# A hybrid decoder layer on eight cores: the second MLP weight converted on chip at first use, and other weight conversions paced differently

### What does this kernel compute?

```python
h = rmsnorm(x, norm1_w); z = h @ w_in
q, k, v, xr, yr, ga, gr = jnp.split(z, split_points, axis=-1)
o_attn = moba_attention(rmsnorm(q), rmsnorm(k), v, rel_bias)   # 8 heads of 64, top-3 blocks of 256
o_rnn  = rg_lru(conv1d4(xr)) * gelu(yr)                        # 1024 channels, scan over the sequence
x = x + (sigmoid(ga) * (o_attn @ w_proj_attn) + sigmoid(gr) * (o_rnn @ w_proj_rnn)) @ w_out
x = x + square(relu(rmsnorm(x, norm2_w) @ w_ff1)) @ w_ff2      # w_ff1 1024 x 4096, w_ff2 4096 x 1024
```

### What was edited?

The eight casts of the second MLP weight (w_2) go. In its place round 0 loads each of the eight 128 x 4096 float32 blocks in four pieces of 512 KB through the SyncE queue into two staging buffers, converts each piece on VectorE into the weight slot, and stores the slot as the bf16 image that rounds 1 to 7 read. The two staging buffers lie on slots 4 and 5 of the K and V rings, so these rings have four slots in place of six until round 0 has ended. The first two blocks are taken within the first MLP product (before its tiles 20 and 26), the others one ahead of each tile of the second. The remaining 22 casts get other markers: four still early in the opening, four after the odd heads of chunk 0, eight after the heads of chunk 1, none in the third stage, and the last six, of the first MLP weight, after the gated tiles of round 0. The float32 w_2 is no longer padded on the host, and the scheduler's cost model gets a lower rate for the GpSimd queue and charges overlap to both queues.

```diff
--- before.py
+++ after.py
@@ -208,13 +208,15 @@
                 if dsem is not None:
                     free[e] = st + cost
                     if e == 'gpsimd':
-                        xfer = nb / 319.0
+                        xfer = nb / 245.0
                     else:
                         xfer = nb / 400.0 + 1.9 * nb / self.run.get(i, 2048)
                     t0 = max(st + cost, dma_pipe[e])
                     o_ = 'sync' if e == 'gpsimd' else 'gpsimd'
                     ov = max(0.0, min(dma_pipe[o_] - t0, xfer))
                     dma_pipe[e] = t0 + xfer + ov
+                    if ov > 0.0:
+                        dma_pipe[o_] += ov
                     finish[i] = t0 + xfer + ov + 2000.0
                 else:
                     fam = self.fam[i]
@@ -451,7 +453,7 @@
     wgat_d = dt_in("w_gat", [8, 128, 7, 520])
     wout_d = dt_in("w_o", [2, 128, 8, 520])
     w1_d = dt_in("w_1", [8, 128, 8, 520])
-    w2_d = dt_in("w_2", [8, 128, 8, 520])
+    w2_d = dt_in("w_2", [8, 128, 4096])
     nw_d = dt_in("nw_col", [128, 16])
     qk_d = dt_in("qk_col", [128, 2])
     relb_d = dt_in("rel_bias", [32, NH])
@@ -583,8 +585,12 @@
         PT = [AR.alloc([1024], BF16) for _ in range(NPT)]
         hk = AR.at(pt0, [8, 256], BF16)
         NG = 6
+        kg0 = (AR.off + 63) // 64 * 64
         kg = [AR.alloc([1024], BF16) for _ in range(NG)]
         vg = [AR.alloc([1024], BF16) for _ in range(NG)]
+        cst = [AR.at(kg0 + 8 * K, [1024], F32), AR.at(kg0 + 20 * K, [1024], F32)]
+        cstk = [['kg4', 'kg5'], ['vg4', 'vg5']]
+        ring = [4]
         NQ = 4
         qb = [AR.alloc([CH], BF16) for _ in range(NQ)]
         oT = [AR.alloc([CH], BF16) for _ in range(2)]
@@ -639,6 +645,18 @@
             wused[nm] = i
             dma('sync', ws[i][:, 0:n_], img, 'ld_ws%d' % i, ['im_' + nm], ['ws%d' % i])
             return i
+
+        cctr = [0]
+
+        def take_conv(nm, src, img):
+            i = wfree.pop(0)
+            wused[nm] = i
+            for pc in range(4):
+                b_ = cctr[0] % 2
+                cctr[0] += 1
+                dma('sync', cst[b_], src[:, pc * 1024:(pc + 1) * 1024], 'cv%d' % b_, [], cstk[b_])
+                op('vector', 'tensor_copy', cstk[b_], ['ws%d' % i], out=ws[i][:, pc * 1024:(pc + 1) * 1024], in_=cst[b_])
+            dma('sync', img, ws[i], 'ci%d' % i, ['ws%d' % i], ['im_' + nm])
 
         def done(nm):
             wfree.append(wused.pop(nm))
@@ -718,7 +736,7 @@
         dma('gpsimd', scr_k[:, 64:80, :], cE_d, 'c4', ['wrow'], ['kE'])
 
         casts = []
-        for src, img, nm, n_ in ((wrnn_d, img_rnn, 'rnn', 4), (wgat_d, img_gat, 'gat', 8), (wout_d, img_o, 'o', 2), (w1_d, img_1, 'w1_', 8), (w2_d, img_2, 'w2_', 8)):
+        for src, img, nm, n_ in ((wrnn_d, img_rnn, 'rnn', 4), (wgat_d, img_gat, 'gat', 8), (wout_d, img_o, 'o', 2), (w1_d, img_1, 'w1_', 8)):
             for i in range(n_):
                 casts.append((nm + str(i), src[i][:, :, 0:512], img[i].rearrange("p (a b) -> p a b", b=512)))
 
@@ -919,7 +937,7 @@
             for t in sorted(x_[0] for x_ in u['g']):
                 g_ = t // 8
                 if g_ not in sl:
-                    s_ = sl[g_] = gnext[0] % NG
+                    s_ = sl[g_] = gnext[0] % ring[0]
                     gnext[0] += 1
                     a_, b_ = g_ * 1024, min((g_ + 1) * 1024, (c + 1) * CH)
                     dma('sync', kg[s_][0:80, 0:b_ - a_], scr_k[h][:, a_:b_], 'lk%d' % s_, ['kE'] + ['dk%d_%d' % (i, h % 2) for i in range(a_ // CH, b_ // CH)], ['kg%d' % s_])
@@ -1143,7 +1161,7 @@
                 for _ in range(4):
                     cast_next('kf0')
             if 4 <= i_ < 8:
-                cast_next('fe0_%d' % (i_ - 4))
+                pass
             if i_ == 8:
                 flip()
         while nx:
@@ -1159,7 +1177,7 @@
             al = []
             for h in range(NH):
                 al += ATT(c, h)
-                if h >= (2, 0, 0)[c]:
+                if (h % 2 or c) and (h or c) and c < 2:
                     al.append((0.01, lambda c=c, h=h: cast_next('att%d_%d' % (c, h - 1) if h else 'att%d_7' % (c - 1))))
             nm = FE_norm(c + 2) + [(0.5, lambda c=c: FE_apply(c + 2))] if c < 2 else []
             if c == 0:
@@ -1190,6 +1208,8 @@
             G = []
             for m in range(8):
                 G.append((6.1, lambda m=m: gating(j, m)))
+                if j == 0 and True:
+                    G.append((0.01, lambda m=m: cast_next('gm0_%d' % m)))
                 G += fn_[2 * m:2 * m + 2] if m < 7 else fn_[14:]
             L += G
             if cn < NCH:
@@ -1203,8 +1223,17 @@
             L += side[0:nf] + [(2.5, norm_stat), (0.5, FEC_apply)]
             side = side[nf:]
             run(att_upto((j + W2F) / 7.0), L)
-            M = [(1.75, lambda f=f: mlp1(j, f)) for f in range(32)] + [(7.0, lambda m=m: mlp2(j, m)) for m in range(8)]
+            M = []
+            conv = [('w2_%d' % g, w2_d[g], img_2[g]) for g in range(8)] if j == 0 else []
+            for f in range(32):
+                if f in (20, 26):
+                    M += [(0.01, lambda x_=x_: take_conv(*x_)) for x_ in conv[f // 26:f // 26 + 1]]
+                M.append((1.75, lambda f=f: mlp1(j, f)))
+            for m in range(8):
+                M += [(0.01, lambda x_=x_: take_conv(*x_)) for x_ in conv[2 + m:3 + m]]
+                M.append((7.0, lambda m=m: mlp2(j, m)))
             run(att_upto((j + 1) / 7.0), M, side)
+            ring[0] = NG
             if not units:
                 flush()
         assert not casts
@@ -1243,7 +1272,7 @@
     shared["pvec"] = np.ascontiguousarray(pv.reshape(128, 88))
     shared["w_rg_a"] = f(inputs["w_rg_a"][0])
     shared["w_rg_i"] = f(inputs["w_rg_i"][0])
-    for nm in ("w_rnn", "w_gat", "w_o", "w_1", "w_2"):
+    for nm in ("w_rnn", "w_gat", "w_o", "w_1"):
         w = shared[nm].reshape(shared[nm].shape[0], 128, -1, 512)
         shared[nm] = f(np.pad(w, ((0, 0), (0, 0), (0, 0), (0, 8))))
     shared.update(_host_consts())
```

### What did one profiled run look like?

The page is one execution under the profiler, slowest core; times in us unless marked ns, Lnnn a source line. Parts: engine busy times, 40 slices in busy tenths (PEclk is TensorE's granted clock), DMA queues, the critical chain, the costliest instruction groups (busy, mean ns, idle before and its releaser), DMA issues.

```text
span 2701.9 us, 38257 instructions; the slowest of 8 cores (2670.6 to 2701.9 us)
## 1 busy us (share of the span) xinstructions
PE 2410.2 (89%) x11141; PEld 1091.7 (40%) x11366; DVE 1113.9 (41%) x1974; ACT 1578.5 (58%) x2303; POOL 472.0 (17%) x368
## 2 busy tenths in 40 slices
PE   4554756699999999999999999999999999999989
PEld 1222322244444444444444444444444444444434
DVE  4444523144453644354443544254324432543231
ACT  2446744464776567755785467676667755775330
POOL 2111110111122111211222012122111202220210
PEclk8777877899999999999999999999999999999999
DMA  8989899975565665666566565553656365535543
GB/s 222 158 155 192 141 151 196 181 237 173 183 204 193 190 201 170 216 196 220 168 200 200 158 203 175 197 187 137 195 192 208 118 197 197 190 118 169 190 167 135
DMA packets 173322, 491.74 MB, mean 182 GB/s; under 512 B 19277, under 2 KB 82277, under 8 KB 144944
## 3 DMA queue, kind: packets, MB, share of 16 engines
q1 hardware_dynamic: 140368, 456.75, 54.2%
q0 software_dynamic: 32752, 32.52, 10.2%
HBM read 453.81 MB, written 97.52 MB: 204 GB/s over the span
## 4 chain that ended last, share of the span: by engine, by line
PE 76%; DMA 13%; SPq 4%; ACT 3%; issue 2%; DVE 1%; POOL 1%; ACTq 0%; DVEq 0%; POOLq 0%
PE bank L537 76%; SPq L543 4%; DMA scr_v<-arena 2%; ACT arena L537 2%; DMA arena<-scr_q 2%; DMA img_rnn<-w_rnn 2%; DMA scr_q<-arena 1%; DVE arena L537 1%; DMA arena<-scr_k 1%; DMA arena<-scr_v 1%; ACT L537 1%; DMA arena<-w_rg_i 1%; DMA arena<-scr_h 1%; DMA arena<-w_rg_a 1%; POOL arena L537 1%
## 5 line engine op out<-in xcount | busy, mean ns | idle before, releaser
L537 PE MATMUL bank<-arena 128*128 128x512 bf16 (+6 forms) x11141 | 2410.2, 374 | 288.4 <-DVE arena L537 66.9
L537 PEld LDWEIGHTS bank<-arena 128*128 128x128 bf16 (+2 forms) x11366 | 1091.7, 99 | 1606.4 <-issue 465.7
L537 ACT ACTIVATE arena<-bank 128x1024 bf16<-128x1024 f32 (+3 forms) x1040 | 795.9, 792 | 590.5 <-PE bank L537 570.4
L537 POOL TENSOR_TENSOR arena<-arena 128x512 bf16<-128x512 f32 (+1 forms) x253 | 312.6, 1237 | 1384.1 <-ACT arena L537 782.7
L537 ACT ACTIVATE arena<-arena 128x512 f32<-128x512 f32 (+2 forms) x722 | 415.5, 599 | 135.2 <-DVE arena L537 84.0
L537 DVE TENSOR_TENSOR arena<-arena 128x512 bf16<-128x512 f32 (+3 forms) x359 | 236.3, 670 | 277.5 <-ACT arena L537 268.8
L537 DVE TENSOR_TENSOR arena<-bank,arena 128x512 f32<-128x512 f32 (+3 forms) x218 | 138.3, 638 | 494.7 <-PE bank L537 339.2
L537 DVE SCALAR_TENSOR_TENSOR arena<-arena 128x512 f32<-128x512 f32 (+2 forms) x385 | 279.8, 753 | 119.6 <-ACT arena L537 108.5
L537 DVE SCALAR_TENSOR_TENSOR arena<-arena,bank 128x512 f32<-128x512 f32 x256 | 175.2, 685 | 365.9 <-PE bank L537 249.8
L537 ACT ACTIVATE arena<-bank,arena 128x512 f32<-128x512 f32 x256 | 169.9, 686 | 168.1 <-PE bank L537 136.0
L537 POOL TENSOR_SCALAR arena<-arena 128x512 f32<-128x512 f32 x64 | 122.7, 1919 | 498.1 <-ACT arena L537 487.9
(11 more groups left out here) (25 smaller groups left out, 61.3 us busy)
## 6 DMA issues: line engine op xcount, KB each, us to landing
arena<-img SPq DMA_DIRECT2D x128, 1024.0 KB, 5.8
arena<-img_gat SPq DMA_DIRECT2D x64, 896.0 KB, 6.0
arena<-img_rnn SPq DMA_DIRECT2D x32, 1024.0 KB, 6.0
arena<-scr_v SPq DMA_DIRECT2D x128, 256.0 KB, 5.5
arena<-xT SPq DMA_DIRECT2D x15, 2048.0 KB, 11.8
arena<-scr_k SPq DMA_DIRECT2D x128, 160.0 KB, 5.2
img<-w POOLq DMA_DIRECT2D x16, 1024.0 KB, 60.3
arena<-img_o SPq DMA_DIRECT2D x16, 1024.0 KB, 5.2
```

Of the source, the lines that this page charges most:

```text
L537: return getattr(e, meth)(**a_)
```

### What were the times without the change?

| | |
|---|---|
| time, median of 3 | 2698.44 us (2694.18 to 2703.61) |
| the profiled execution | 2703.7 us; span of its slowest core 2701.9 us |
| spans of the eight cores | 2670.6 to 2701.9 us |
| TensorE matmul busy | 2410.2 us, 89% of the span |
| VectorE, ScalarE, GpSimd busy | 1113.9, 1578.5, 472.0 us |
| bytes moved by DMA | 491.74 MB, 182 GB/s on average |
| HBM | 453.81 MB read, 97.52 MB written |

### Faster or slower?

Run time went down by 3.1%.

The changed kernel takes 2616.82 us (median; 2607.91 to 2618.26) against 2697.02 us before, a ratio of 0.9692 with a 95% interval of 0.9664 to 0.9721: 80 us less by the medians and 83 by the ratio. In some executions the cores of one die ran longer at a lower granted clock; ratios here are of mean times of the other executions. The profiled execution took 2607.91 us, its slowest core 2606.2 us.

What follows compares the result with a forecast made beforehand. The prediction took the opening to be bounded by DMA and the rest by TensorE. It took 100 us off the opening and charged 20 us in round 0: 2698 - 100 + 20 = 2618 us, range 2570 to 2680 us.

Steps and rivals of the forecast that it cites:

- the eight casts of w_2: Opening: removing these eight casts, at 9.2 us each, frees 74 us of engine time where the DMA engines are full.
- The six moved casts: Opening: six casts moved into round 0's gating take 55 us of engine time out of the full stretch.
- most of them would fit into free DMA time of round 0: Round 0: some 350 us with over 40% of DMA free, so most of the moved casts and float32 pieces fit.
- The discount on the opening: Opening: of 129 us of engine time only 100 us is taken, for store and reload chains, ScalarE and fewer ring slots.
- The 20 us for round 0: Round 0, second half of the MLP: late float32 pieces hold up VectorE and then TensorE, charged at 20 us.
- The sum: Whole kernel: 2698 us less 100 for the opening plus 20 for round 0 gives 2618 us.
- The strongest way to the other side: Round 0: 32 pieces landing after 17.5 us, two at a time, give back 150 us, about 2750 us; slower 0.07.
- Two lengths that it worked with: Round 0: second MLP product taken as some 130 us, the round as some 350 us.
- The size of the conversion's traffic: Round 0: float32 pieces bring 16.8 MB more than the image loads they replace, 56 us of engine time.

### Why was the prediction right?

It forecast 2618 us, and 2617 was measured. The direction and the mechanism hold. That the number came within 1 us is luck: two of its sizes were off in opposite ways.

- **The main cause.** The opening was bound by full DMA engines (a share of 0.95 over the first 577 us, with TensorE idle for over a third of them), and the eight casts of w_2 were a part of what filled them. Two variants of the changed kernel that convert nothing on chip, one with the eight casts in the opening and one without any preparation of w_2, differ by 2.75% of the time before, 74 us (68 in the mean span of the eight cores). The prediction had counted 74 us of engine time for them, eight at 9.2 us.
- **The six moved casts** were counted at 55 us off the opening. With the old markers put back the output projections of round 0 began 56 us later, some 50 when counted at equal numbers of matmuls, so the term was about right. That most of them would fit into free DMA time of round 0 was right only in part: at the first output tile, where both kernels have done the same number of matmuls, 33 us are left, and the whole kernel with the old markers is 27 us slower.
- **The discount on the opening** was the term that was mis-sized. The prediction took 129 us of engine time and trusted 100 of it, for the chains of stores and reloads. The output projections began 126 us earlier, about 120 at equal numbers of matmuls, and the engine time up to there fell by 129 us. Some 26 us of this came by a way that the sum did not name: the same 1514 recorded matmuls took 319 in place of 345 us, at a granted clock of 0.88 in place of 0.80. With the old scheduler model and the old markers the discount would have been apt: leaving the w_2 casts out of the kernel before gave 57 of 74 us.
- **The 20 us for round 0.** The conversion alone cost some 13 us in the second MLP product at equal numbers of matmuls, 13 in the mean span of the cores, and 22 in the slowest core (0.9692 against 0.9609 without any preparation of w_2; the two intervals come within 0.0023 of each other). So the charge was about right for the conversion, but some 17 us that went beside the moved casts, up to the first output tile, were not charged.
- **The sum.** In the two profiled executions the lead at equal numbers of matmuls is about 120 us after the opening, 103 at the first output tile, 89 at the last one of round 0, and 96 at the end: the opening gave some 20 us more than forecast, and round 0 took back some 31 in place of 20. These two executions lie farther apart than the medians (2703.7 and 2607.9 us against 2697 and 2617), and it is the medians' 80 that meets 100 - 20.
- **The strongest way to the other side**, pieces that land after 17.5 us each and give back 150 us against a second MLP product of some 130, did not come: the pieces landed after 7.8 us in the median. VectorE did stand before them, for 28.6 us. Two lengths that it worked with stand in no row: the second product took 87 us before, not 130, and a round some 298 us, from the last output tile of round 0 to that of round 1, not 350.
- **The size of the conversion's traffic** was right: 56 us of engine time estimated from the bytes, 52 in the shares of the stretches.
- **Not in the prediction:** the scheduler's new cost model, without any cast moved, is worth 11 us (ratio 0.9960). From there the variants go, in turn, by 21 us for the new markers with six casts moved (and the smaller K and V rings, which no run separated), 74 for the eight casts, and 22 back for the conversion. In the mean spans these steps are 6, 28, 68 and 13 us. That they add up to the whole is no check, since each is the difference of neighbours.
- **Left open:** the moved place alone does not explain the result. With w_2 prepared by the same casts in round 0 behind tiles of the first MLP product, the opening was as short, but the kernel took 2646 us, 29 more than with the conversion. That variant also puts the work earlier in the round than the conversion does, so how much of the 29 us is the costlier cast (83 against 52 us of engine time) and how much the place was not separated.

### What carries over to other kernels?

Where the DMA engines are full, price a preparation step in engine time (share of its queue times the stretch, by the number of transfers). Here 74 us of engine time came back as 68 to 74 us under the new order of instructions, and as 57 under the old one. Work moved to another stage is not free because that stage has DMA to spare on average: look at the few tens of microseconds into which it falls, and at the loads and stores that stand beside it. Where a scheduler orders the instructions, compare stretches at equal counts of work: a stretch between two stores that grew from 13 to 35 us held two and a half times the matmuls. Converting at first use spares the reload of what the cast has just written, and it can be spread behind the tiles that use it; here it took 52 us of engine time in place of 83.

### What did the runs show of the hardware?

- A DMA that casts 2 MB of float32 in HBM into 1 MB of bf16 in HBM cost some 9.2 us of 16 engines in the opening of the kernel before (the queue's share, 44.7% of 620 us, over 30 casts; it holds 2 MB of other transfers too), and some 10 us in round 0 (83 us for eight). It landed after 60 us in the median in the kernel before:

```profile
img<-w POOLq DMA_DIRECT2D x16, 1024.0 KB, 60.3
```

  Beside such casts a 1 MB load of another queue landed after 32 us in the median, and after 8.5 in the same part of a program without casts there.
- VectorE's conversions of 128 x 1024 from float32 to bf16 within SBUF, in the page's group of the kernel after (busy us in total, mean ns | idle before them, and what ended it; the 32 of w_2 and six of the opening):

```profile
L539 DVE CAST arena<-arena 128x1024 bf16<-128x1024 f32 x38 | 29.6, 781 | 34.9 <-DMA arena<-w 28.6
```

  All 32 at 0.78 us are some 25 us of an engine that is busy for 44% of the span; more time passed in waiting for the pieces. The Trainium skill, VectorE: DVE Perf Modes, gives this engine a clock of 0.96 GHz in "Specifications" and says in "Walkthrough: the 8-slice pipeline in each mode" that a copy with one source, both sides in SBUF, can run at twice the rate even in float32. By an estimate from that clock 0.78 us are some 750 cycles for 1024 columns, so the trace agrees that one column per cycle is not the limit.
- TensorE's granted clock over the opening was 0.80 where it stood idle for 232 of 577 us, and 0.88 where it stood idle for 132 of 451 us; the matmuls recorded there, 1514 in both, took 26 us less in sum.
